# Reordering the state-space mixer of the second layer on all five queues

### What does this kernel compute?

```python
decay  = jnp.exp(jnp.where(lower, cum[..., :, None] - cum[..., None, :], -jnp.inf))
scores = jnp.einsum('bhnid,bhnjd->bhnij', qc, kc) * decay
y_intra = jnp.einsum('bhnij,bhnjv->bhniv', scores, vc)
...
ys = bhld(y_ssd) + d_skip[:, None] * xs
ys = rms_norm(ys.reshape(b, l, SSD_INNER) * jax.nn.silu(z), ssd_norm_w)
return jnp.concatenate([yr, ys], axis=-1) @ w_out
```

### Which lines change?

It computes the same and moves work within the queues.

- Arguments are made for one direction at a time (`decay_arguments(q)`), in an order written out by hand between weighing, scaling and gating. `ea` gets a fifth buffer, in tiles 9 to 11 of `t1`, where the gates of the retention half stood: its first use (head 4) waits for all four gate products. From head 5 on a buffer is used again, and the wait is for `ssd_weighted(0)`, from head 7 for `ssd_weighted(1)`.
- On PE spreads 4 and 5 come before the group norm's spreading, 6 to 10 between and behind its tiles, `ssd_weighted(0)` before spread 11, `ssd_scores(1)` before spread 13, `ssd_weighted(1)` before spread 14.
- On ACT the square root follows the third direction, not the second; the four `round_y` stand behind directions 8 to 11, not behind all.
- On POOL one unit of `lows` moves from behind head 1 to behind head 0, and `square_sum(1)` from behind head 7 to behind head 5.
- On DVE the four low parts, all ahead of the last weighing before, are put behind the arguments of 15 (tile 0), behind the last weighing (1 and 2) and behind the last sum of squares (3).

```diff
--- before.py
+++ after.py
@@ -323,7 +323,7 @@
 
         t1_flat, vr_flat = (v.rearrange("p a b -> p (a b)") for v in (t1, vr))
         ea = [rows3(v) for v in (t1_flat[:, 0:1536], scratch[:, 6144:7680], scratch[:, 2048:3584],
-                                 t1_flat[:, 3072:4608])]
+                                 t1_flat[:, 3072:4608], t1_flat[:, 4608:6144])]
         eb = [rows3(v) for v in (t1_flat[:, 1536:3072], vr_flat[:, 0:1536])]
         sn_sum, sn_one = scratch[:, 3584:4096], scratch[:, 7680:8192]
 
@@ -1073,21 +1073,28 @@
                                          start=True, stop=True)
                 last.then_inc(s["gn_sum"], 1)
                 spread(3)
+                spread(4)
+                spread(5)
                 pe.wait_ge(s["gn_inv"], 1)
                 group_spread(0)
                 group_spread(1)
-                spread(4)
+                spread(6)
                 group_spread(2)
+                spread(7)
                 group_spread(3)
-                spread(5)
-                for p in range(3):
-                    for q in range(max(4 * p + 4, 6), 4 * p + 8):
-                        spread(q)
-                    if p == 0:
-                        pe.wait_ge(s["gn_done"], 4)
-                    if p == 1:
-                        ssd_scores(1)
-                    ssd_weighted(p)
+                spread(8)
+                spread(9)
+                spread(10)
+                pe.wait_ge(s["gn_done"], 4)
+                ssd_weighted(0)
+                spread(11)
+                spread(12)
+                ssd_scores(1)
+                spread(13)
+                ssd_weighted(1)
+                spread(14)
+                spread(15)
+                ssd_weighted(2)
 
                 def rest(k):
 
@@ -1623,7 +1630,7 @@
             def ssd_decays(q):
 
                 h, d = divmod(q, 2)
-                e = ea[h % 4] if d == 0 else eb[h % 2]
+                e = ea[h % 5] if d == 0 else eb[h % 2]
                 act.wait_ge(s["sd_arg"], q + 1)
                 far = decay_bank(q)[:, L0:L1]
                 for i in range(2):
@@ -1634,19 +1641,19 @@
                     last = act.activation(part, part, ACT.Exp, bias=ngs[:, d, i, h:h + 1])
                 last.then_inc(s["sd_e"], 1)
 
-            ssd_decays(0)
-            ssd_decays(1)
+            for q in range(3):
+                ssd_decays(q)
             act.wait_ge(s["gn_sum"], 1)
             act.activation(gn_inv, bank[5][:, 0:32], ACT.Sqrt, bias=EPS).then_inc(s["gn_std"], 1)
-            for q in range(2, 2 * RH):
-                ssd_decays(q)
 
             def round_y(k):
                 act.wait_ge(s["h_work"], h_count[0] + k + 1)
                 act.activation(h_hi[:, k, :], y1[:, k, :], ACT.Copy).then_inc(s["h_round"], 1)
 
-            for k in range(4):
-                round_y(k)
+            for q in range(3, 2 * RH):
+                ssd_decays(q)
+                if 8 <= q < 12:
+                    round_y(q - 8)
             act.wait_ge(s["sn_sum"], 1)
             act.activation(token_std[:, :], bank[5][:, 0:TT], ACT.Sqrt, scale=1.0 / 512, bias=EPS)\
                .then_inc(s["sn_std"], 1)
@@ -1778,13 +1785,14 @@
 
                 pool.wait_ge(s["sd_e"], 2 * h + 2)
                 for i in range(3):
-                    last = pool.tensor_tensor(ea[h % 4][:, i, :], ea[h % 4][:, i, :], eb[h % 2][:, i, :], ALU.add)
+                    last = pool.tensor_tensor(ea[h % 5][:, i, :], ea[h % 5][:, i, :], eb[h % 2][:, i, :], ALU.add)
                 last.then_inc(s["sd_sum"], 1)
-                if h == 1:
+                if h == 0:
                     lows(ph["out1"].first_unit + AHEAD + 1)
                 if h == 4:
                     square_sum(0)
-            square_sum(1)
+                if h == 5:
+                    square_sum(1)
             square_sum(2)
             lows(len(all_units))
 
@@ -2472,23 +2480,26 @@
                     dve.wait_ge(s["rt_y"], p + 1)
                     dve.tensor_tensor(sq_r[p], y1[:, p, :], y1[:, p, :], ALU.mult).then_inc(s["gn_in"], 1)
 
-                def decay_arguments(h):
-
-                    if h >= 2:
+                def decay_arguments(q):
+
+                    h, d = divmod(q, 2)
+                    e = eb[h % 2] if d else ea[h % 5]
+                    if d and h >= 2:
                         dve.wait_ge(s["sd_sum"], h - 1)
-                    if h == 3:
+                    if not d and h == 3:
                         dve.wait_ge(s["gn_gate"], 1)
-                    if h >= 4:
-                        dve.wait_ge(s["sd_o"], h // 2 - 1)
-                    for d, e in ((0, ea[h % 4]), (1, eb[h % 2])):
-                        dve.wait_ge(s["sd_b"], 2 * h + d + 1)
-                        g = decay_bank(2 * h + d)
-                        mask = C1("after" if d == 0 else "before", 2)
-                        gl = g[:, L0:L1].unsqueeze(1).to_broadcast([P, 2, LAT])
-                        gc = g[:, 0:L0].unsqueeze(1).to_broadcast([P, 2, LAT])
-                        dve.tensor_tensor(e[:, 0:2, 0:L0], gc, mask, ALU.add)
-                        dve.tensor_tensor(e[:, 2, :].rearrange("p (a b) -> p a b", a=2), gl, mask, ALU.add)\
-                           .then_inc(s["sd_arg"], 1)
+                    if not d and h == 4:
+                        dve.wait_ge(s["gn_gate"], 4)
+                    if not d and h >= 5:
+                        dve.wait_ge(s["sd_o"], (h - 5) // 2 + 1)
+                    dve.wait_ge(s["sd_b"], q + 1)
+                    g = decay_bank(q)
+                    mask = C1("after" if d == 0 else "before", 2)
+                    gl = g[:, L0:L1].unsqueeze(1).to_broadcast([P, 2, LAT])
+                    gc = g[:, 0:L0].unsqueeze(1).to_broadcast([P, 2, LAT])
+                    dve.tensor_tensor(e[:, 0:2, 0:L0], gc, mask, ALU.add)
+                    dve.tensor_tensor(e[:, 2, :].rearrange("p (a b) -> p a b", a=2), gl, mask, ALU.add)\
+                       .then_inc(s["sd_arg"], 1)
 
                 for p in range(4):
                     ret_weigh(p)
@@ -2497,6 +2508,8 @@
                 decay_arguments(0)
                 keep_ret(3)
                 decay_arguments(1)
+                decay_arguments(2)
+                decay_arguments(3)
 
                 def gate_ssd(p):
 
@@ -2509,7 +2522,7 @@
                     dve.tensor_tensor(y, y, t1[:, 12 + p, :], ALU.mult).then_inc(s["sn_in"], 1)
 
                 def ssd_weigh(h):
-                    q = ea[h % 4]
+                    q = ea[h % 5]
                     dve.wait_ge(s["sd_sum"], h + 1)
                     for i in range(3):
                         dve.wait_ge(s["sd_s"], 3 * (h // 4) + i + 1)
@@ -2519,39 +2532,54 @@
                     dve.wait_ge(s["h_round"], h_count[0] + k + 1)
                     low(h_lo[:, k, :], y1[:, k, :], h_hi[:, k, :]).then_inc(s["h_split"], 1)
 
-                dve.wait_ge(s["gn_std"], 1)
-                dve.reciprocal(gn_inv, gn_inv).then_inc(s["gn_inv"], 1)
-                for i in range(4):
+                def scale_group(i):
                     dve.wait_ge(s["gn_spread"], i + 1)
                     dve.wait_ge(s["gn_gate"], i + 1)
                     dve.scalar_tensor_tensor(out=y1[:, i, :], in0=bank[5 + i % 2][:, :], scalar=S("gn_w")[:, i:i + 1],
                                              in1=y1[:, i, :], op0=ALU.mult, op1=ALU.mult).then_inc(s["gn_done"], 1)
-                    if i == 1:
-                        ssd_weigh(0)
-                        decay_arguments(2)
+
+                ssd_weigh(0)
+                dve.wait_ge(s["gn_std"], 1)
+                dve.reciprocal(gn_inv, gn_inv).then_inc(s["gn_inv"], 1)
+                decay_arguments(4)
+                decay_arguments(5)
+                scale_group(0)
+                scale_group(1)
+                decay_arguments(6)
+                ssd_weigh(1)
+                decay_arguments(7)
+                scale_group(2)
+                decay_arguments(8)
+                scale_group(3)
                 dve.wait_ge(s["gn_done"], 4)
                 for k in range(4):
                     dve.nop().then_inc(s["h_work"], 1)
-                for h in range(1, RH):
-                    if h % 2:
-                        if h + 2 < RH:
-                            decay_arguments(h + 2)
-                        if h == RH - 1:
-                            for k in range(4):
-                                lower(k)
-                        ssd_weigh(h)
-                        if h > 1:
-                            gate_ssd(h // 2 - 1)
-                    else:
-                        ssd_weigh(h)
-                        if h + 2 < RH:
-                            decay_arguments(h + 2)
+                decay_arguments(9)
+                ssd_weigh(2)
+                decay_arguments(10)
+                ssd_weigh(3)
+                decay_arguments(11)
+                gate_ssd(0)
+                decay_arguments(12)
```

(13 more changed lines are left out.)

### What does the profiler show before the change?

The page is one execution under the profiler, slowest core; times in us unless marked ns, Lnnn a source line. Parts: engine busy times, 40 slices in busy tenths (PEclk is TensorE's granted clock), DMA queues, the critical chain, the costliest instruction groups (busy, mean ns, idle before and its releaser), DMA issues.

```text
span 1558.7 us, 22275 instructions
## 1 busy us (share of the span) xinstructions
PE 1442.4 (93%) x8800; PEld 1217.3 (78%) x8800; DVE 872.5 (56%) x1550; ACT 667.6 (43%) x1075; POOL 777.1 (50%) x359
## 2 busy tenths in 40 slices
PE   5999977999999998875999999999999999899997
PEld 3878777999988887642778888888888765899997
DVE  3688656777566678567566544440116749444421
ACT  3436634444443132665342222222225467454442
POOL 0523305888763443556334444444344550478885
PEclk9999988999989999976999999999999989999999
DMA  9757504777774562100236555543333340356664
GB/s 365 254 177 263 186 1 162 260 241 245 241 281 159 186 186 68 55 28 1 81 112 216 185 187 187 186 161 92 98 91 102 93 137 1 109 151 190 188 186 125
DMA packets 71319, 242.96 MB, mean 156 GB/s; under 512 B 7472, under 2 KB 13104, under 8 KB 70832
## 3 DMA queue, kind: packets, MB, share of 16 engines
q1 hardware_dynamic: 68800, 237.15, 45.9%
q10 hardware_dynamic: 2416, 4.39, 0.9%
HBM read 239.42 MB, written 1.05 MB: 154 GB/s over the span
## 4 chain that ended last, share of the span: by engine, by line
PE 49%; DVE 3%; ACT 2%; DMA 1%; issue 1%; POOL 1%; DVEq 0%; ACTq 0%
PE bank L522 14%; PE bank L523 14%; PE bank L524 14%; PE bank L935 1%; PE cond_a L935 1%; PE cond_a L995 1%; DMA raw<-in_uq 1%; PE bank L656 1%; POOL w_lo L1746 1%; PE bank L657 1%; PE bank L943 1%; ACT w_hi L1246 1%; PE bank L660 1%; DVE h_lo L1803 1%; PE bank L955 0%
## 5 line engine op out<-in xcount | busy, mean ns | idle before, releaser
L1746 POOL TENSOR_TENSOR w_lo<-raw,w_hi 128x1024 fp32r<-128x1024 f32 (+3 forms) x306 | 714.2, 2342 | 729.2 <-ACT w_hi L1246 716.5
L1246 ACT ACTIVATE w_hi<-raw 128x1024 fp32r<-128x1024 f32 (+3 forms) x301 | 309.4, 1030 | 595.4 <-PE bank L524 544.3
L522 PE MATMUL bank<-h_hi,w_hi 128*128 128x256 f32 (+2 forms) x1604 | 527.0, 329 | 8.1 <-POOL w_lo L1746 4.8
L523 PE MATMUL bank<-h_lo,w_hi 128*128 128x256 f32 (+2 forms) x1604 | 524.5, 327 | 0.0
L524 PE MATMUL bank<-h_hi,w_lo 128*128 128x256 f32 (+2 forms) x1604 | 524.1, 327 | 0.0
L522 PEld LDWEIGHTS bank<-h_hi,w_hi 128*128 128x128 f32 (+1 forms) x1604 | 301.1, 188 | 44.7 <-POOL w_lo L1746 6.2
L524 PEld LDWEIGHTS bank<-h_hi,w_lo 128*128 128x128 f32 (+1 forms) x1604 | 301.1, 188 | 30.6
L523 PEld LDWEIGHTS bank<-h_lo,w_hi 128*128 128x128 f32 (+1 forms) x1604 | 301.1, 188 | 30.0
L1803 DVE TENSOR_TENSOR hidden_lo<-work,hidden_hi 128x256 fp32r<-128x256 f32 (+1 forms) x66 | 113.4, 1718 | 159.2 <-ACT hidden_hi L1318 159.2
L522 PE MATMUL bank<-hidden_hi,w_hi 128*128 128x256 f32 (+1 forms) x528 | 168.4, 319 | 2.3 <-POOL w_lo L1746 2.3
L523 PE MATMUL bank<-hidden_lo,w_hi 128*128 128x256 f32 (+1 forms) x528 | 168.9, 320 | 0.0
(11 more groups left out here) (409 smaller groups left out, 1838.2 us busy)
## 6 DMA issues: line engine op xcount, KB each, us to landing
raw<-in_up SPq DMA_DIRECT2D x132, 512.0 KB, 3.8
ada_w<-in_ada SPq DMA_DIRECT2D x128, 512.0 KB, 4.6
raw<-in_down SPq DMA_DIRECT2D x48, 448.0 KB, 3.7
raw<-in_out SPq DMA_DIRECT2D x24, 512.0 KB, 3.8
raw<-in_down SPq DMA_DIRECT2D x24, 512.0 KB, 3.5
raw<-in_in SPq DMA_DIRECT2D x24, 512.0 KB, 3.7
arena<-in_ada SPq DMA_DIRECT2D x16, 512.0 KB, 11.8
raw<-in_uq SPq DMA_DIRECT2D x12, 384.0 KB, 3.2
```

The source lines that it names most:

```text
L522: pe.matmul(out, w_h, x_h, start=first, stop=False)
L523: pe.matmul(out, w_h, x_l, start=False, stop=False)
L1246: act.activation(part_slot(w_hi, f, u), raw_slot(f, u), ACT.Copy).then_inc(s["rounded"], 1)
L1746: pool.tensor_tensor(part_slot(w_lo, f, u), raw_slot(f, u), part_slot(w_hi, f, u).bitcast(F32), ALU.subtract).then_inc(s["split"], 1)
```

### How long did it take before?

| | |
|---|---|
| runs | 1549.72, 1557.3, 1561.16 us, median 1557.3 us |
| the profiled execution | 1560.51 us, its span 1558.7 us |
| mean granted TensorE clock | 0.959 of full speed |
| busy in the span | PE 93%, DVE 56%, POOL 50%, ACT 43% |
| span without large transfers in this mixer | about 640 to 760 us |

### Did it help?

Faster: a run takes 0.68% less time than it did.

The changed kernel took 1545.39 us (median of 10 runs, 1541.1 to 1550.17) beside 1557.51 us for the one before (10 runs, 1549.72 to 1561.16). The ratio is 0.9932, 95% interval [0.9916, 0.9949]: 12.1 us at the medians, where 12.2 were forecast. The ratio with its interval allows 7.9 to 13.1 us, so that the last tenth of the agreement is luck.

What follows compares the result with a forecast made beforehand. No engine was full: a chain of waits, with ACT the queue to follow. 8.6 us up to direction 15 (front's 0.7 included) and 3.6 in the tail made 12.2, so 1557.3 - 12.2 = 1545.1 us, range 1536 to 1556.

Steps and rivals of the forecast that it cites:

- Front: Start of the state-space stage up to direction 3, which was to start at 685.05 instead of 685.79: 0.7 us gained.
- The 2.8 us called a loss: Direction 1, its arguments now behind `keep_ret(3)` and its square, was to start at 677.6 instead of 674.78.
- Directions 3 to 15: ACT's twelve periods, 27.8 us, plus roundings and waits: direction 15 was to start at 719.1 instead of 727.75, 8.6 us earlier.
- 2.2 of roundings: The four `round_y` now among ACT's directions 3 to 15, charged 2.21 us on its path.
- 4.0 of waits: ACT's waits for arguments between directions 3 and 15: 2.6 us at five places, 0.7 each at 10 and 14.
- The fifth buffer: Buffer for the arguments: claimed only to put the first reuse off from head 4 to head 5; no size given.
- Tail: From direction 15 to the last weighing, which was to start near 725.8; 3.6 us go from the path.
- The low parts' 3.6: Four low parts that stood ahead of the last weighing on DVE; moving them was to save 3.6 us.
- The last block: `ssd_weighted(3)` on PE: was to start near 727.7 instead of 739.96 and take 4.50 us, bounds 2.73 and 5.39.
- The first rival: PE keeps its clock and its blocks run at 2.4 GHz: a gain of 15.0 to 17.6 us; chance 0.20.
- The second rival: In-order queues trade one wait for another, PE's blocks delaying ACT: a loss of 2.5 us, 1559.8; chance 0.06.
- The unit of `lows`: Unit of `lows` moved earlier on POOL, taking 2.41 us: claimed to cost nothing, POOL otherwise waiting for direction 3.

Runs made afterwards that it cites:

- run 7: Changed kernel with the arguments of direction 1 ahead of `keep_ret(3)`, as in the kernel before the change; stage 71.92 us, one run.
- Run 6: Changed kernel with the four roundings behind all exponentials and low part 0 behind the last weighing with parts 1 and 2; stage 73.41 us, one run.
- run 2: Kernel before the change with the fifth buffer alone, all orders as they were; stage 85.33 us, one run.
- run 4: Changed kernel with four buffers instead of five, the arguments of direction 8 moved; ratio 1.0014 to the kernel before the change, stage 81.50 us.
- run 1: Kernel before the change with only the four low parts moved behind the last weighing; ratio 0.9996 to the unmodified kernel, stage 81.76 us.
- after: The changed kernel itself against the kernel before the change; 1545.39 us, ratio 0.9932, stage 73.40 us.
- Run 3: Kernel before the change with the fifth buffer and PE's spreads 8 to 10 ahead of pair 0's weighted values; ratio 0.9985, stage 84.33 us.
- Run 10: Changed kernel with four added PE products, results overwritten, in the gap ahead of `ssd_weighted(3)`; ratio 0.99 to the kernel before the change, stage 70.38 us.
- run 8: Changed kernel with `square_sum(1)` back behind the loop over heads; stage 71.97 us, one run.

### Why was the prediction right?

- **Front.** Forecast 0.7 earlier at direction 3, measured 13.33 - 12.82 = 0.5. The 2.8 us called a loss were there (direction 1 at 5.25 instead of 2.32), but run 7 shows that they cost 0.4: direction 2 was not ready sooner. The root's load and the switch back took 1.30 each, with no wait between.
- **Directions 3 to 15.** Forecast 27.8 + 2.2 of roundings + 4.0 of waits = 34.0, measured 46.09 - 12.82 = 33.27. The parts were wrong. The trace shows 2.7 us of waits: 1.32 ahead of direction 10, where 0.7 were taken, 0.15 ahead of 14, where 0.7 were taken, and 1.2 at 7, 13 and 15 instead of 2.6 at five places. Run 6 shows that the roundings, charged 2.2, fill time that would be a wait without them. The queue was wrong too: from direction 10 on ACT doesn't decide. Its arguments wait for `ssd_weighted(0)`, as the prediction said, and from there DVE works without a gap to the arguments of direction 15, as the rows above show. In all nine profiles of this order with five buffers direction 15 starts 15.45 or 15.46 us behind the start of arguments 10, whether direction 3 came at 10.8 or 12.9. That ACT's work with its charges came to nearly the same time was luck.
- **The fifth buffer.** The prediction said that it only puts the first reuse off. It had the time right, but gave no price: the buffer apart gives nothing (run 2), the order apart nothing beyond the low parts (run 4), and both together 69.21 - 60.58 = 8.6 us from direction 3 on (run 1 against after). Run 3 frees the wait ahead of direction 8 alone and makes the last block 1.9 earlier; which part of the rest is PE's order and which DVE's, no run takes apart.
- **Tail.** From the start of direction 15 to the last weighing 6.7 us were forecast (719.1 to 725.8) and 6.70 measured; but 0.47 of it was the gate's second operation, and POOL's sum 3.8 and not 4.17. The low parts' 3.6 were 3.7 alone.
- **The last block** was taken at 4.50 and took 5.39 us, inside its stated bounds. It started 67.50 - 54.71 = 12.8 us earlier, not 12.2; less these 0.9 and some small terms that makes the 11.6. The first rival, that the clock stays up, did not come about (0.56 from 718 to 724). Run 10 shows what it would have been worth at the last block: 5.39 - 2.80 = 2.6 (the prediction's 1.8 counted from 4.50).
- **The second rival** needed 16.2 us of ACT's idle time between directions 3 and 15; 3.2 were left beside the roundings.
- **The unit of `lows`** cost nothing: the sum of head 1 came 0.07 us behind its exponentials, and POOL then waited 22.43 us ahead of the next unit.

### What carries over to other kernels?

Where a ring of buffers stalls, look for the second resource that is taken in the same order: here a buffer was worth nothing without the bank that stood behind a block on another queue, and the order nothing without the buffer. Follow a queue's idle time rather than its work, and ask of each instruction put into it whether it falls into a wait that stays anyway. When one queue has been relieved, look for another that now works without a gap: here it was DVE from direction 10 on. Price a block that comes after a gap at the lower clock (here 5.39 us against 2.80), or give the engine something to do in the gap.

### What did the hardware show?

Operations of DVE with two SBUF operands had no fixed duration beside POOL. The gate's second operation took 0.69 alone, 0.81 in the trace of before and 1.74 here at 716.03; a low part took 0.69 alone and 1.39 to 1.6 beside POOL. POOL's sums stretch too: 8.03 us for two of them instead of 7.5. Weighing, with one operand in PSUM, took 1.87 or 1.88 us for its three products in both kernels, beside POOL too. The time ahead of the first exponential differs by up to 11.5 us (664.90 to 676.39) between profiles of programs that are the same up to there, about as much as the whole effect of the change; the stage, measured within one trace, repeated to 0.02 us (73.40 and 73.38) where the clock fell alike, and was 71.97 at the other level in run 8, whose edit moved nothing.
